# Two-layer hybrid step: the expert gather in rounded halves, and the order around each mixing step

## The edit

1. **Gather.** The normalised tokens leave PSUM as a rounded half HNHI (ACT, fp32r) and a rest HNLO (DVE, four subtractions, new); SEL becomes SELR (fp32r). `gather` does 16 fp32r matmuls with HNHI into banks 1 and 3, signals, then 16 with HNLO into banks 6 and 7, and signals again. ACT copies XHI after the first signal; DVE copies XLO after the second (copies in place of subtractions), ahead of the next job's unit 0 rather than behind it.
2. **First unit.** PE does unit 0 of the next job (`first_unit`) between `turn_weights` and the scatter.
3. **Table.** A one-column Silu stands at the head of each job on ACT, so the activation table loaded there is Silu's; the copies run with it.
4. **Mixing step, ACT.** `prep_rkv` of chunk c+2 stands before the `outputs` copies of chunk c.
5. **Mixing step, PE.** `prep_norm` stands behind the first `level_z`; `prep_hat` writes bank 7 and no longer waits for DVE's reads of bank 6; grams signal and wait by bank (q in the order 0, 2, 1, 3); `outputs` alternates between the two heads of a pair.

SBUF areas are laid out anew for this (HNLO, HNHI and SELR lie over areas free by then).

```diff
             def gram(e, c, p, k):
                 use = 4 * c + 2 * (k - 1) + e
...
+                for q in (0, 2, 1, 3):
+                    if use and q in (0, 2):
+                        pe.wait_ge(gram_sbuf, 2 * use - 1 + q // 2)
...
-                last.then_inc(gram_psum, 1)
+                    if q in (1, 3):
+                        last.then_inc(gram_psum, 1)
...
             def prep_hat(c):
-                pe.wait_ge(prep_dve, 6 * c + 5)
+                if not (isinstance(c, int) and c < 2):
+                    pe.wait_ge(gn_root, c - 1)
                 for n in range(4):
-                    last = nc.tensor.transpose(PS[6][:, P * n:P * n + P], HATT[:, n], IDENT)
+                    last = nc.tensor.transpose(PS[7][:, P * n:P * n + P], HATT[:, n], IDENT)
...
-                if prep is not None:
-                    prep_norm(prep[0])
                 for n in range(1, 6):
                     for e in range(2):
                         level_z(e, c, p, n)
+                    if prep is not None and n == 1:
+                        prep_norm(prep[0])
...
-                for c in range(C):
-                    for g in range(G):
-                        last = mm(PS[1 + 2 * (c // 4)][:, P * (c % 4):P * (c % 4) + P], HN[:, g, P * c:P * c + P],
-                                  SEL[:, g], start=(g == 0), stop=(g == G - 1))
-                last.then_inc(gather_psum, 1)
+                for banks, part in (((1, 3), HNHI), ((6, 7), HNLO)):
+                    for c in range(C):
+                        for g in range(G):
+                            last = mm(PS[banks[c // 4]][:, P * (c % 4):P * (c % 4) + P], part[:, g, P * c:P * c + P],
+                                      SELR[:, g], start=(g == 0), stop=(g == G - 1))
+                    last.then_inc(gather_psum, 1)
...
+            def first_unit(j):
+                pe.wait_ge(xhi_ready, j + 1)
+                pe.wait_ge(x_split, j + 1)
+                gate_up("exp", NS * j + NS, j, 0, 0, 1)
+
             def job(j):
-                pe.wait_ge(x_split, j + 1)
                 swiglu("exp", NS * j + NS, j, 1, lambda: gather(j + 1))
                 turn_weights(j + 1)
+                first_unit(j + 1)
                 pe.wait_ge(ey_sbuf, j + 1)
...
                 for f in (solve0, solve1):
                     for e in range(2):
                         f(e, c)
-                outputs(c)
                 if ahead is not None:
                     prep_rkv(ahead)
+                outputs(c)
...
             def job(j):
+                fn(WARM[:, 1:2], WARM[:, 0:1], ACT.Silu)
                 hidden = swiglu("exp", NS * j + NS, j, 1)
                 hidden(NS - 1)
+                gathered(j + 1)
                 split("exp", 2 * FFN_LOADS, j)
-                gathered(j + 1)
...
+            for b in range(4):
+                half = slice(512 * (b % 2), 512 * (b % 2) + 512)
+                dve.wait_ge(hn_sbuf, b + 1)
+                last = tt(HNLO[:, b // 2, half], PS[b], HNHI[:, b // 2, half].bitcast(F32), ALU.subtract)
+            last.then_inc(hn_split, 1)
             dve.wait_ge(logit_exp, 1)
```

More of the change, by code:

```diff
@@ L665, in gram @@
                 use = 4 * c + 2 * (k - 1) + e
-                if use == 0:
+                if k == 1 and e == 0:
                     pe.wait_ge(prep_pool, 3 * c + 3)
[L668 to L672, removed]
+                for q in (0, 2, 1, 3):
+                    if use and q in (0, 2):
+                        pe.wait_ge(gram_sbuf, 2 * use - 1 + q // 2)
                     rows, cs = heads(q)
@@ L743, in outputs @@
                     pe.wait_ge(gn_root, c)
[L744 to L753, removed]
@@ L754, in outputs @@
-                for hl in range(2):
-                    for e in range(2):
-                        rows = slice(N * hl, N * hl + N)
-                        out = PS[7][rows, TT + N * e:TT + N * e + N]
-                        mm(out, U[e][:, 2 * hl], HATN[p][:, 2 * e, rows], start=True, stop=False)
-                        last = mm(out, VN[p][:, 0, rows], HATN[p][:, 2 * e + 1, rows], start=False, stop=True)
+                for g in range(G):
+                    both = [(q, *heads(q)) for q in (g, 2 + g)]
+                    for e in range(2):
+                        for q, rows, cs in both:
+                            mm(PS[7][rows, cs], VN[p][:, g, rows], GK[p][e][:, q, 1], start=(e == 0), stop=False)
+                    if g:
+                        for e in range(2):
+                            for q, rows, cs in both:
+                                mm(PS[7][rows, cs], S0P[p][rows, e], AR[p][e][rows, 1, cs], start=False, stop=False)
+                    for e in range(2):
+                        for q, rows, cs in both:
+                            mm(PS[7][rows, cs], U[e][:, q], GB[p][e][:, q, 1], start=False, stop=(e == 1))
@@ new lines, in outputs @@
+                for e in range(2):
+                    both = [(hl, slice(N * hl, N * hl + N)) for hl in range(2)]
+                    cols = slice(TT + N * e, TT + N * e + N)
+                    for hl, rows in both:
+                        mm(PS[7][rows, cols], U[e][:, 2 * hl], HATN[p][:, 2 * e, rows], start=True, stop=False)
+                    for hl, rows in both:
+                        last = mm(PS[7][rows, cols], VN[p][:, 0, rows], HATN[p][:, 2 * e + 1, rows],
+                                  start=False, stop=True)
@@ L1347, in _ @@
             for b in range(4):
[L1348 to L1349 removed]
+                fn(HNHI[:, b // 2, 512 * (b % 2):512 * (b % 2) + 512], PS[b], ACT.Copy).then_inc(hn_sbuf, 1)
             act.wait_ge(logit_ready, 1)
```

56 lines of the change are left out of this document (30 added, 26 removed).

## The computation

```
layer 0: h = modulate(x);  r, k, v = xr @ wr, xk @ wk, xv @ wv
         kk = k*k_k, divided by its norm over each head       # "the key's head sum" of squares
         S_t = S_{t-1}*w + (S_{t-1} @ -kk) (kk*a)^T + v k^T;  y_t = S_t r    # both directions
         y = group_norm(y) + bonus;  x += gate * rms_norm((y*g) @ wo);  then a dense SwiGLU
layer 1: attention, then top-2 of 8 experts:
         probs = softmax(h @ router_w + router_b);  keep the best two, weights normalised
         out = sum_e combine[:, e] * swiglu(h, wg[e], wu[e], wd[e])
```

## Where the time went without the edit

| | us |
|---|---|
| median of 3 runs (lowest, highest) | 1979.45 (1978.12, 1985.19) |
| the profiled execution: time / span | 1977.64 / 1975.9 |
| modulation and first projections, up to the first mixing step | about 0 to 127 |
| eight mixing steps | about 127 to 516 |
| dense SwiGLU of layer 0 and what surrounds it | about 516 to 820 |
| attention, routing | about 820 to 1020 |
| nine expert jobs, 103.3 each | about 1020 to 1958 |

### Profiler output for the unedited kernel

The page is one execution under the profiler, slowest core; times in us unless marked ns, Lnnn a source line. Parts: engine busy times, 40 slices in busy tenths (PEclk is TensorE's granted clock), DMA queues, the critical chain, the costliest instruction groups (busy, mean ns, idle before and its releaser), DMA issues.

```text
span 1975.9 us, 32557 instructions
## 1 busy us (share of the span) xinstructions
PE 1777.9 (90%) x11460; PEld 1438.2 (73%) x11460; DVE 1283.3 (65%) x1884; ACT 995.5 (50%) x1355; POOL 132.3 (7%) x208
## 2 busy tenths in 40 slices
PE   4978888887879999799849999999999999999997
PEld 2757777766758886598748878787878787878785
DVE  4345556555155553222159888888989898989897
ACT  1322222220134444123128777777778787878685
POOL 0222323222000000011000000000000000000000
PEclk8979999998889999799879999999999999999999
DMA  9431111020465526542519888898979797979890
GB/s 403 197 138 40 40 40 40 3 88 3 172 276 192 191 99 227 227 146 90 213 55 362 329 342 345 311 370 306 372 282 376 301 373 296 374 290 364 311 358 22
DMA packets 61367, 442.86 MB, mean 224 GB/s; under 512 B 7008, under 2 KB 8160, under 8 KB 10080
## 3 DMA queue, kind: packets, MB, share of 16 engines
q1 hardware_dynamic: 59184, 437.81, 57.7%
q10 hardware_dynamic: 1584, 2.79, 0.4%
q0 software_dynamic: 512, 1.05, 0.2%
HBM read 438.99 MB, written 2.62 MB: 223 GB/s over the span
## 4 chain that ended last, share of the span: by engine, by line
PE 82%; DVE 8%; DMA 3%; issue 2%; ACT 2%; POOL 1%; ACTq 0%; DVEq 0%; POOLq 0%; SPq 0%
PE PS L856 33%; PE PS L885 17%; PE PS L611 4%; PE PS L943 3%; PE PS L588 3%; PE PS L1033 2%; PE PS L1053 2%; PE PS L675 2%; PE PS L568 2%; DMA MIX<-w_mod 2%; PE PS L552 1%; PE PS L948 1%; PE PS L684 1%; DVE MIX L1614 1%; PE PS L873 1%
## 5 line engine op out<-in xcount | busy, mean ns | idle before, releaser
L1486 DVE TENSOR_TENSOR LO<-W,HI 128x1024 fp32r<-128x1024 f32 x662 | 782.3, 1220 | 114.1 <-ACT HI L1086 67.0
L1086 ACT ACTIVATE HI<-W 128x1024 fp32r<-128x1024 f32 x662 | 690.5, 1063 | 137.7 <-PE PS L856 84.4
L856 PE MATMUL PS<-HI,XHI 128*128 128x512 f32 x968 | 391.0, 404 | 28.0 <-ACT XHI L1285 14.1
L856 PE MATMUL PS<-HI,XLO 128*128 128x512 f32 x968 | 379.2, 392 | 0.0
L856 PE MATMUL PS<-LO,XHI 128*128 128x512 f32 x968 | 292.9, 391 | 1.1 <-DVE LO L1486 0.6
L856 PEld LDWEIGHTS PS<-HI,XHI 128*128 128x128 f32 x968 | 182.3, 188 | 67.2 <-ACT HI L1086 17.9
L856 PEld LDWEIGHTS PS<-LO,XHI 128*128 128x128 f32 x968 | 180.7, 188 | 45.6 <-DVE LO L1486 6.2
L856 PEld LDWEIGHTS PS<-HI,XLO 128*128 128x128 f32 x968 | 182.6, 189 | 35.0
L885 PE MATMUL PS<-HI,HHI 128*128 128x512 f32 x484 | 189.4, 391 | 1.5 <-ACT HHI L1262 1.5
L885 PE MATMUL PS<-HI,HLO 128*128 128x512 f32 x484 | 188.5, 389 | 0.0
L885 PE MATMUL PS<-LO,HHI 128*128 128x512 f32 x484 | 145.5, 389 | 0.0
(11 more groups left out here) (279 smaller groups left out, 2173.5 us busy)
## 6 DMA issues: line engine op xcount, KB each, us to landing
W<-w_exp SPq DMA_DIRECT2D x298, 1024.0 KB, 6.2
W<-w_ffn SPq DMA_DIRECT2D x33, 1024.0 KB, 4.8
W<-w_mod SPq DMA_DIRECT2D x32, 1024.0 KB, 13.1
MIX<-w_mod SPq DMA_DIRECT2D x16, 1024.0 KB, 16.7
W<-w_rkv SPq DMA_DIRECT2D x8, 1792.0 KB, 7.6
W<-w_qkv SPq DMA_DIRECT2D x8, 1536.0 KB, 7.2
W<-w_o SPq DMA_DIRECT2D x1, 4096.0 KB, 12.2
W<-w_o SPq DMA_DIRECT2D x1, 3072.0 KB, 11.0
```

What stands on the lines that cost most here:

```text
L856: last = mm(PS[2 * (s % 2) + g], x[:, 2 * n + k, T * g:T * g + T], w[:, 512 * k:512 * k + 512], start=(n == 0 and k == 0 and i == 0 and le ...
L1086: fn(HI[:, u % NBUF], raw_unit(phase, u), ACT.Copy).then_inc(hi_ready, 1)
L1486: tt(LO[:, u % NBUF], raw_unit(phase, u), HI[:, u % NBUF].bitcast(F32), ALU.subtract)\
```

## Measured

New time over old: 0.977, so faster.

The changed kernel takes 1935.18 us (median of 4 runs, 1931.87 to 1936.53), the kernel before, run beside it, 1982.26: the ratio is 0.977, with a 95% interval from 0.976 to 0.979. 1939 was forecast. The profiled execution took 1934.04 us with a span of 1932.3, so between the two profiled executions 43.6 us are gone, where the sum said 40.

What follows compares the result with a forecast made beforehand. PE was taken as the bound: nearly always issuing in jobs, waiting in a ring with DVE and POOL in mixing. Mixing 33 plus jobs 7 made 40 us, so 1939 us; range 1923 to 1960, the forecast's own 1929 to 1949.

Steps and rivals of the forecast that it cites:

- The ends of the mixing part: Mixing outside the middle boundaries: 3.5 us before step 0, 5.9 at 0 to 1, 2.0 at 6 to 7, 2.2 after.
- the seven job boundaries: Expert jobs: 1.0 from the filled gap, less 1.2 waiting for LO, plus 1.3 from the table; 7.7 us in all.
- job 0's gain: First expert job: the earlier XHI and the table load bring about 2.2 us.
- The boundary's 3.4 us: Each of five mixing boundaries, steps 1 to 6: 1.45 at the step's start, 1.1 from transposes, 0.85 from grams.
- Half clock in the middle: Level matmuls at 1.2 GHz after the idle stretch, at two of five middle boundaries: 2.4 us more to gain.
- the 1.45: Mixing step's start: from the parameters' end to the first level_d 2.2 us in place of 3.65.
- count nothing inside the loop: Mixing outputs: alternating heads shortens 4.9 us to about 2.8, but DVE's tail ends later, so no gain inside the loop.
- bare outputs: Outputs of step 7, covered by no tail: alternating heads gains 2.2 us.
- rival (d): Mixing steps: PE's clock falls in idle and stays down through the projections, 11.6 us per step, 2009 us; chance 0.05.
- (a): Gather: fp32r stationary loads cost less, 9 gathers gain 1.0 to 1.8 us each, 1923 to 1930 us; chance 0.14.
- (c): Gather: 0.229 us per matmul, 3.7 us more for each of 9 gathers, 1972 us; chance 0.07.
- (b): Mixing ring keeps its pace: only transposes and early copies count, 18 us in all, 1954 us; chance 0.14.

Runs made afterwards that it cites:

- mixing alone: The kernel before with only parts 4 and 5 of the change, the jobs as they were; 1941.04 us, ratio 0.979 to the kernel before.

## Looking back

### Why the prediction held, and where its terms were off

The total was met within 4 us, in part by luck: misses of both signs stand in it. The ends of the mixing part gave 6.5 us more than the sum had and the seven job boundaries 1.0 more; 2.2 were lost outside the edits and 1.7 of job 0's gain did not come.

**The boundary's 3.4 us** were right in mechanism and size: 1.3 for the head sum (1.45 in the sum), 1.19 for the transposes (1.1), 0.87 for the grams (0.85), each by undoing the edit. They are not the whole. Where the clock didn't fall, a step went from 49.13 us (step 4 before) to 45.00 (step 4 of the run without the table, which has the changed kernel's mixing instructions); 0.8 of these 4.1 us is carried by no single edit. The windows of steps 3 and 4 before, and that step 4:

```profile
233.18:283.60 50.42, 44.21 (x569) 35.71 (x569) 29.55 (x65) 13.98 (x28) 14.52 (x22) 0.97 0.11 39
283.60:332.73 49.13, 42.90 (x571) 34.61 (x569) 29.55 (x66) 11.45 (x24) 14.54 (x22) 1.00 0.11 40
```

```profile
262.32:307.32 45.00, 41.48 (x570) 33.47 (x569) 29.40 (x65) 12.59 (x26) 14.53 (x22) 1.00 0.12 44
```

**Half clock in the middle** was put at 2.4 us to be won, and there the sum was wrong. The falls did not go: before, three of the five boundaries had one (step 3 above has it, step 4 not), now all five have. At full clock the five steps would have given about 20.6 us (5 x 4.13, an estimate from these windows); the falls took 1.5 of that back, and 19.1 stands next to 17.0 + 2.4 by luck.

**What the early copies do** was put wrongly. The sum had them as a condition of the 1.45; taken back alone they cost nothing, since the shorter outputs end early enough for late copies. Only without both is the boundary long again.

**The outputs** "count nothing inside the loop": right for the path. But with them short, PE stands 2.4 us ahead of the head sum, its clock falls behind that stop, and a step is 0.9 us longer than with long outputs; where it doesn't fall, a step with short outputs takes the same 45.00 us (the window above; 45.00 for step 4 with long ones too). This is rival (d), at its place but not at its size: 3.4 us at 1.2 GHz at each of the five boundaries, not a clock that stays down through the projections, and so 4.5 us (5 x 0.90), not 70. What was held against it, full clock in the earlier trace rows in spite of a stop in each step, came from a window that holds no fall. Late copies bear on it too: the outputs alternate there, the stop lies ahead of lora, and only two of the five boundaries have a fall.

**The ends of the mixing part** were sized too low, for more than one reason. Step 0 to 1 gave 7.2 us instead of 5.9. From the parameters' end to level_d it fell by 3.2 (6.15 to 2.97) and not by 3.95; but from level_d to the parameters' end it fell by 4.0 (43.15 to 39.14) and not by 1.95, and 2.0 of this are the outputs (41.15 with outputs head by head, at full clock). The sum had bare outputs only behind step 7; no tail covers those of step 0 either.

The start gave 5.2 instead of 3.5, but four executions with the same instructions up to there have the first level_d between 126.83 and 130.38, so that the 1.7 us between can't be told from chance.

Step 6 to 7 gave 5.5 us instead of 2.0. The windows of step 6, before and after:

```profile
432.82:481.79 48.97, 36.41 (x513) 30.34 (x511) 29.29 (x64) 9.11 (x17) 13.28 (x20) 0.82 0.17 72
```

```profile
401.39:444.82 43.43, 31.14 (x509) 25.75 (x509) 28.05 (x61) 9.54 (x18) 13.30 (x20) 0.90 0.21 89
```

The clock is 0.82 before and 0.90 after, so that of 48.97 us some 17.6 lay at half clock (2 x 0.18 x 48.97), and of 43.43 us 8.7. The sum had no term for that. But it is not all: the run without the first unit, with the same mixing instructions, took 45.72 us there at about as much half clock as the kernel before:

```profile
403.27:448.99 45.72, 35.43 (x509) 29.38 (x509) 28.04 (x61) 10.03 (x19) 13.30 (x20) 0.81 0.21 86
```

So about 3.3 of the 5.5 us (48.97 less 45.72) came without less half clock, 2.3 with it. What carries the part of the 3.3 above the sum's 2.0 stays open.

**Outside the edits** the sum had nothing, and 2.2 us were lost between the last mean and the router. Both executions had 68 us at half clock there; where it fell differs, and the first 64 output products of layer 0 took 15.6 us before and 16.7 after. The cause of the other 1.1 us is not shown.

**The jobs.** 8.7 us over seven boundaries against 7.7. The pieces came as written: nothing from the first unit (1.0 less 1.2 in the sum, 0.0 measured), 1.3 from the table, a wait of 1.00 us for LO where 1.2 stood. Routing lost 2.1 (2.3). The router's 0.12 us a record has its last microsecond at half clock; at full clock it is 0.11, so the gather's price, unchanged, was read rightly. Job 0 gave 0.5 instead of 2.2, since its gather lay wholly at half clock, 7.06 us instead of 5.50:

```profile
985.58 7.06 PE PS L1044 x32
```

**The rivals.** (a) and (c) fall with the gather's 3.52 us (3.57 before). (b) falls with the grams' 0.87 us and the head sum's 1.3.

### What to carry to other kernels

Undo one edit at a time and read the stage, not the total: here three small edits carried most of the mixing gain (3.4 of 3.8 us a step), one unit moved ahead carried nothing, and two were each other's cover. Where PE must wait anyway, a little slower work in front of the wait can be better than a stop, because what follows the stop may run at 1.2 GHz; look at the clock behind each wait, and at more than one window, before you shorten what stands ahead of it. A gap that is filled on one engine has its price where the next engine's queue is no longer covered, so move the queue's unurgent piece (here the selection) too.

### What the runs showed of the hardware that was not expected

Four executions share their mixing instructions (the changed kernel, mixing alone, without the first unit, without the table). At 17 of their 20 middle boundaries a stop of 2.4 to 2.6 us of a busy PE was followed by half clock, for 3.4 us or, in three cases, 6.8. Stops of 2.0 to 2.3 us were followed by it at three of five boundaries of the kernel before, stops of 3.5 to 3.7 us (the head sum in front) at four of five, and stops of 0.37 to 0.59 us (outputs head by head, two executions) at none of ten. So whether the clock falls behind a stop of a few us differs from one execution to the next. A gather of fp32r matmuls with a 128x128 stationary operand takes 0.11 us a record whether 128 or 8 columns move, so that splitting one float32 matmul into two of fp32r cost nothing and won nothing. Stages with the same instructions differed between single executions by up to 9 us: from the last group-norm product to the router's products eleven of fourteen executions took 486.2 to 489.2 us with 68 to 72 at half clock, the other three 493.0 to 495.1 with 85 to 89. A single execution's total says little on an edit of a few us, its stages say more.
